# Weights of the first stage split by transfers from GpSimd: rounding by a cast, the remainder by an add onto the negative

### What is the reference?

```python
xn = rmsnorm(x, norm_mix_pre)
proj = xn @ w_in                       # q, k, v, o, gates i and f, u (2 x 1024), merge gates (2 x 1024)
h = mlstm(q, k, v, ig, lf, C, n, m)    # matrix memory, 4 heads x 256, chunkwise
ya = (rmsnorm_heads(h) * sigmoid(o)) @ w_proj_a
yb = silu(layernorm(causal_dwconv(glu(u)))) @ w_proj_b + b_proj_b
mix = (sigmoid(ga) * ya + sigmoid(gb) * yb) @ w_out
x = x + rmsnorm(mix)
up = causal_dwconv(rmsnorm(x) @ w_up)
x = x + rmsnorm((gelu(up_1) * up_2) @ w_down)
```

### What does the change do?

It concerns the tiles 3 to 64 of w_in, 62 in all. Tiles 0 to 2 and everything after w_in are made as before.

- GpSimd issues a transfer that casts tile n from memory straight into `fhi` (`whole` on GpSimd, raises `w_cast`). It waits for the same `grp_done` as SP's load did, and SP's load is left out.
- ScalarE, at the place of its rounding copy, waits for `w_cast` and writes `flo` = -`fhi` (`minus`).
- GpSimd waits for that and issues a second transfer of the same tile from memory, which is added onto `flo` (`rest` on GpSimd, `accum_op`), so that `flo` = weight - `fhi`. It raises one of two semaphores `w_acc`, by the parity of n.
- TensorE waits for `w_acc` in place of `w_lo`. VectorE's subtraction is left out.
- GpSimd's loop over the steps becomes a loop over the slots, with the pow of a step in its slot, and then, at a tile's end, the adding transfer of the tile after the next and the casting transfer of the one after that.
- To free semaphores, `xc_out` is counted on `c_sto` and `ft_out` on `m_sto`, with the counts shifted. Counts of `w_in` and `w_lo` are shifted where tiles no longer raise them.

```diff
+BY_POOL = [sum(1 for i in range(3, N_IN) if i % 3 == s) for s in range(3)]
+N_BY_DVE = 3
+LO0 = N_IN - N_BY_DVE
+ACC_IN = [16 * sum(1 for i in range(N_BY_DVE, n + 1) if i % 2 == n % 2) for n in range(N_IN)]
...
@@ block.sync
                     sp.wait_ge(grp_done, s + 1)
-                    weights(tile + 3)
+                    if tile + 3 >= N_IN:
+                        weights(tile + 3)
                     tile += 1
...
                     sp.wait_ge(xc_set, j + 1)
-                    sp.dma_start(scr_xc[j], cs[j % 2][:, :]).then_inc(xc_out[j % 2], 16)
+                    sp.dma_start(scr_xc[j], cs[j % 2][:, :]).then_inc(c_sto[j % 2], 16)
...
@@ block.gpsimd
-            for i in range(len(STEPS)):
-                p = i % 2
-                pool.wait_ge(dsm, 5 * i + 5)
-                pool.tensor_tensor(sm[p][:, 6:7], sm[p][:, 4:5], eps[:, 1:2], ALU.pow).then_inc(rs_set, 1)
+
+            def whole(n):
+                pool.dma_start(fhi[n % 3][:, :], wts[n]).then_inc(w_cast, 16)
+
+            def rest(n):
+                pool.wait_ge(w_hi, n + 1)
+                pool.dma_start(flo[n % 3][:, :], wts[n], accum_op=ALU.add).then_inc(w_acc[n % 2], 16)
+
+            tile = 0
+            for s in range(NS):
+                i = step_at(s, 1)
+                if i is not None:
+                    p = i % 2
+                    pool.wait_ge(dsm, 5 * i + 5)
+                    pool.tensor_tensor(sm[p][:, 6:7], sm[p][:, 4:5], eps[:, 1:2], ALU.pow).then_inc(rs_set, 1)
+                if is_last(s) and SLOTS[s][0][0] not in ("mu", "var"):
+                    tile += 1
+                    if N_BY_DVE <= tile + 1 < N_IN:
+                        rest(tile + 1)
+                    if N_BY_DVE <= tile + 2 < N_IN:
+                        pool.wait_ge(grp_done, s + 1)
+                        whole(tile + 2)
...
@@ block.tensor
                     if c == 0:
-                        pe.wait_ge(w_lo, n + 1)
+                        if n < N_BY_DVE:
+                            pe.wait_ge(w_lo, n + 1)
+                        else:
+                            pe.wait_ge(w_acc[n % 2], ACC_IN[n])
...
@@ block.scalar
+            def minus(n):
+
+                act.wait_ge(w_cast, 16 * (n + 1 - N_BY_DVE))
+                act.activation(flo[n % 3][:, :], fhi[n % 3][:, :].bitcast(F32), ACT.Copy, scale=-1.0).then_inc(w_hi, 1)
...
                 if is_last(s) and kind not in ("mu", "var"):
-                    if n + 2 >= 3:
+                    if N_BY_DVE <= n + 2 < N_IN:
+                        minus(n + 2)
+                    elif n + 2 >= N_IN:
                         whole(n + 2)
                     n += 1
...
@@ block.vector
                 if s and is_last(s - 1) and SLOTS[s - 1][0][0] not in ("mu", "var"):
-                    if n + 2 >= 3:
+                    if n + 2 >= N_IN:
                         rest(n + 2)
                     n += 1
```

More of the change, by code:

```diff
@@ L136 @@
 CONV0, CONV_SLOTS = 11, 18
+BY_POOL = [sum(1 for i in range(3, N_IN) if i % 3 == s) for s in range(3)]
+C_STORED = 32 * KB // 2
+N_BY_DVE = 3
+LO0 = N_IN - N_BY_DVE
+ACC_IN = [16 * sum(1 for i in range(N_BY_DVE, n + 1) if i % 2 == n % 2) for n in range(N_IN)]
 def taps_at(s):
@@ L214 @@
 DH_W = FB // 2 * P
-W_DOWN = (16 * FB, 16 * (N_RING // 3))
+W_DOWN = (16 * FB, 16 * (N_RING // 3 - BY_POOL[0]))
 N_DN = N_STR + (FB - N_PLAIN) * len(PAIR)
@@ L444, in build @@
         w_lo = sem("w_lo")
+        w_cast = sem("w_cast")
+        w_acc = [sem(f"w_acc{s}") for s in range(2)]
         grp_done = sem("grp_done")
@@ L490, in build @@
         xc_set = sem("xc_set")
-        xc_out = [sem(f"xc_out{s}") for s in range(2)]
         csq_sq = sem("csq_sq")
@@ L550, in build @@
         y_half = sem("y_half")
-        ft_out = sem("ft_out")
         y_sto = [sem(f"y_sto{s}") for s in range(2)]
@@ L649, in _ @@
                     for j in range(2):
-                        sp.wait_ge(c_sto[j], 32 * KB // 2)
+                        sp.wait_ge(c_sto[j], C_STORED)
                         sp.dma_start(cs[j][:, :], scr_c[j]).then_inc(cs_in[j], 16)
@@ L654, in _ @@
                     sp.wait_ge(xc_set, j + 1)
-                    sp.dma_start(scr_xc[j], cs[j % 2][:, :]).then_inc(xc_out[j % 2], 16)
+                    sp.dma_start(scr_xc[j], cs[j % 2][:, :]).then_inc(c_sto[j % 2], 16)
                     if j + 2 < KB:
                         sp.wait_ge(csq_sq, j + 1)
-                        sp.wait_ge(xc_out[j % 2], 16 * (j // 2 + 1))
+                        sp.wait_ge(c_sto[j % 2], C_STORED + 16 * (j // 2 + 1))
                         sp.dma_start(cs[j % 2][:, :], scr_c[j + 2]).then_inc(cs_in[j % 2], 16)
@@ L661, in _ @@
                     for j in range(2):
-                        sp.wait_ge(xc_out[j], 16 * KB // 2)
+                        sp.wait_ge(c_sto[j], C_STORED + 16 * KB // 2)
                 for j in range(KB):
@@ L800, in _ @@
                     sp.wait_ge(ft_set, 2 * FB)
-                    sp.dma_start(ffn_tail, ftail[:, :]).then_inc(ft_out, 16)
+                    sp.dma_start(ffn_tail, ftail[:, :]).then_inc(m_sto, 16)
                 if c and m == 3:
@@ L807, in _ @@
             sp.wait_ge(y_sto[1], 32)
-            sp.wait_ge(ft_out, 16)
-            sp.wait_ge(m_sto, 16)
+            sp.wait_ge(m_sto, 32)
             for j in range(2):
@@ L984, in _ @@
             for n in range(KB):
-                pe.wait_ge(w_lo, PB0 + n + 1)
+                pe.wait_ge(w_lo, PB0 + n + 1 - LO0)
                 for c in range(NC):
@@ L992, in _ @@
             for n in range(KB):
-                pe.wait_ge(w_lo, PA0 + n + 1)
+                pe.wait_ge(w_lo, PA0 + n + 1 - LO0)
                 for c in range(NC):
@@ L1024, in _ @@
                     if m not in seen:
-                        pe.wait_ge(w_lo, WO0 + m + 1)
+                        pe.wait_ge(w_lo, WO0 + m + 1 - LO0)
                 else:
@@ L1044, in _ @@
                     pe.wait_ge(plain_set, PLAIN_EVAC[q - 6])
-                pe.wait_ge(w_lo, lo_of(j, 1))
+                pe.wait_ge(w_lo, lo_of(j, 1) - LO0)
                 if (j, t) == (0, 0):
@@ L1102, in _ @@
                             pe.wait_ge(o_log, 8)
-                    pe.wait_ge(w_lo, lo_of(j, A_TURN[prod]))
+                    pe.wait_ge(w_lo, lo_of(j, A_TURN[prod]) - LO0)
                     if j == N_PLAIN and prod in (5, 6, 7, 4):
@@ L1141, in _ @@
                     if k % (FB // 2) == 0:
-                        pe.wait_ge(w_lo, N_WLO + 2 * n + k // (FB // 2) + 1)
+                        pe.wait_ge(w_lo, N_WLO + 2 * n + k // (FB // 2) + 1 - LO0)
                     if m == 0:
@@ L1160, in whole @@
             def whole(n):
-                act.wait_ge(w_in[n % 3], 16 * (n // 3 + 1))
+                act.wait_ge(w_in[n % 3], 16 * (n // 3 + 1 - (n >= N_IN) * BY_POOL[n % 3]))
                 act.activation(fhi[n % 3][:, :], fraw[n % 3][:, :], ACT.Copy).then_inc(w_hi, 1)
+            def minus(n):
+                act.wait_ge(w_cast, 16 * (n + 1 - N_BY_DVE))
+                act.activation(flo[n % 3][:, :], fhi[n % 3][:, :].bitcast(F32), ACT.Copy, scale=-1.0).then_inc(w_hi, 1)
             act.preload_act_table_set("natural_log_exp_and_others")
```

### What does the profiler show before the change?

The page is one execution under the profiler, slowest core; times in us unless marked ns, Lnnn a source line. Parts: engine busy times, 40 slices in busy tenths (PEclk is TensorE's granted clock), DMA queues, the critical chain, the costliest instruction groups (busy, mean ns, idle before and its releaser), DMA issues.

```text
span 1973.9 us, 30733 instructions
## 1 busy us (share of the span) xinstructions
PE 1945.8 (99%) x12807; PEld 1922.5 (97%) x12807; DVE 1267.3 (64%) x1653; ACT 773.5 (39%) x1417; POOL 23.5 (1%) x59
## 2 busy tenths in 40 slices
PE   9999999999999999999999998999999999999997
PEld 8999999999999999999999998999999999899997
DVE  6886777776777754353444446977767767645363
ACT  5322222322323234463122345654544544635342
POOL 0000000000000000000000000000000000000000
PEclk9999999999999999999999999999999999999999
DMA  3221112112111334556431304122212212555554
GB/s 132 65 73 48 50 47 86 55 53 91 55 55 55 113 111 155 193 175 220 170 133 43 136 26 144 59 78 88 77 67 87 78 66 96 195 197 201 197 180 156
DMA packets 90138, 212.61 MB, mean 108 GB/s; under 512 B 15372, under 2 KB 50572, under 8 KB 90000
## 3 DMA queue, kind: packets, MB, share of 16 engines
q1 hardware_dynamic: 90000, 210.64, 31.7%
HBM read 160.24 MB, written 50.37 MB: 107 GB/s over the span
## 4 chain that ended last, share of the span: by engine, by line
PE 93%; DVE 4%; ACT 1%; issue 1%; DMA 1%; SPq 0%; POOL 0%; DVEq 0%; ACTq 0%; POOLq 0%
PE ps L853 18%; PE ps L855 18%; PE ps L854 18%; PE ps L1112 7%; PE ps L1113 7%; PE ps L1114 7%; PE ps L1146 4%; PE ps L1147 4%; PE ps L1148 4%; PE ps L924 2%; PE ps L921 1%; PE ps L904 1%; PE ps L901 1%; PE ps L922 1%; DVE glo L2159 0%
## 5 line engine op out<-in xcount | busy, mean ns | idle before, releaser
L853 PE MATMUL ps<-rx,fhi 128*128 128x364 f32 (+2 forms) x1776 | 593.6, 334 | 0.0
L855 PE MATMUL ps<-rx,flo 128*128 128x364 f32 (+2 forms) x1776 | 579.6, 326 | 0.0
L854 PE MATMUL ps<-rx,fhi 128*128 128x364 f32 (+2 forms) x1776 | 579.4, 326 | 0.0
L853 PEld LDWEIGHTS ps<-rx,fhi 128*128 128x128 f32 x1776 | 334.1, 188 | 1.9 <-issue 0.2
L854 PEld LDWEIGHTS ps<-rx,fhi 128*128 128x128 f32 x1776 | 334.1, 188 | 1.5
L1847 DVE SCALAR_TENSOR_TENSOR cacc<-glub,pars,cacc 128x1118 f32<-128x1118 f32 x240 | 331.6, 1382 | 5.6
L855 PEld LDWEIGHTS ps<-rx,flo 128*128 128x128 f32 x1776 | 333.8, 188 | 0.0
L1146 PE MATMUL ps<-ghi,dhi 128*128 128x384 f32 (+1 forms) x528 | 173.7, 329 | 4.2 <-DVE glo L2159 3.4
L1148 PE MATMUL ps<-ghi,dlo 128*128 128x384 f32 (+1 forms) x528 | 172.6, 327 | 0.0
L1147 PE MATMUL ps<-glo,dhi 128*128 128x384 f32 (+1 forms) x528 | 172.6, 327 | 0.0
L2152 DVE TENSOR_TENSOR dlo<-draw,dhi 128x1408 fp32r<-128x1408 f32 x48 | 77.7, 1625 | 123.1 <-ACT dhi L1564 123.1
(11 more groups left out here) (272 smaller groups left out, 3970.0 us busy)
## 6 DMA issues: line engine op xcount, KB each, us to landing
fraw<-wts SPq DMA_DIRECT2D x84, 512.0 KB, 3.7
draw<-wdn SPq DMA_DIRECT2D x48, 704.0 KB, 4.2
uraw<-wts SPq DMA_DIRECT2D x44, 512.0 KB, 4.3
scr_g<-cva SPq DMA_DIRECT2D x22, 512.0 KB, 2.6
graw<-scr_g SPq DMA_DIRECT2D x43, 192.0 KB, 4.1
fx<-x SPq DMA_DIRECT2D x8, 544.0 KB, 8.3
scr_ga<-spl SPq DMA_DIRECT2D x8, 544.0 KB, 5.1
scr_gb<-spl SPq DMA_DIRECT2D x8, 544.0 KB, 4.7
```

Source lines behind the costliest of these rows:

```text
L853: pe.matmul(b, hi[:, w], src[:, his[k], cols], start=(k == 0), stop=False)
L854: pe.matmul(b, hi[:, w], src[:, los[k], cols], start=False, stop=False)
L855: mm = pe.matmul(b, lo[:, w], src[:, his[k], cols], start=False, stop=(k == KB - 1))
```

### How long did it take before?

| | |
|---|---|
| median of 3 runs | 1977.46 us (1976.04 to 1978.02) |
| the profiled execution | 1975.72 us |
| its span, first to last instruction | 1973.9 us |
| mean granted clock of TensorE | 0.996 |
| first stage (w_in and mLSTM) | from the start to about 919 us |
| tiles of w_proj_b, w_proj_a, w_out | about 919 to 1240 us |
| up-projection, down-projection | the rest |

### What was predicted before the run?

TensorE, busy 1945.8 of 1973.9 us, bounds the kernel. 7.8 (first stall) + 2.7 (clock) + 3.9 (crowded tiles) - 1.2 (VectorE's gain) = 13.2 us, carried to the median: 1990.7 us, range 1978 to 2040.

### Did it help?

Run time went up by 0.51%.

| | before | after |
|---|---|---|
| median, us | 1976.75 | 1988.66 |
| lowest to highest, us | 1975.72 to 1978.02 | 1985.44 to 1990.06 |
| profiled execution, us (its span) | 1975.72 (1973.9) | 1985.44 (1983.3) |
| VectorE busy, us | 1267.3 | 1198.6 |
| HBM read, MB | 160.24 | 192.75 |

The changed kernel is slower: the ratio is 1.0051, 95% interval 1.0039 to 1.0063, or 11.9 us. Measured twice more beside the kernel before, it was 8.5 and 10.4 us slower (1.0042, 1.0026 to 1.0057; 1.0053, 1.0038 to 1.0068). The forecast was 1990.7.

The account below looks back on a forecast made before the run.

Parts of the forecast that it names:

- What bounds it: Stage of w_in: TensorE is the bound, so relieving VectorE, ScalarE or SP's queue returns at most about 3 us.
- The prices: GpSimd's transfers of 512 KB: casting one 5.0 us (3.7 to 7.2), accumulating one 7.2 us (3.7 to 10.4).
- The first tile: Tile 3, near 54 us, has no lead: TensorE stalls 7.8 us (3.0 to 13.2), plus 2.7 us of clock.
- C + A - 4.4: TensorE's stall at tile 3 in us, C being the casting transfer's time and A the accumulating transfer's: 7.8.
- The clock behind it: After the stall at tile 3 the granted clock falls to 0.50, adding 2.7 us.
- Ordinary tiles: Later tiles outside the crowded stretch leave the accumulating transfer 10.4 to 10.6 us; at 7.2 us it is hidden.
- tile 4's cast is hidden: Tile 4's casting transfer, queued behind tile 3's accumulating one on GpSimd, is covered by some 7 us.
- the first rival: Accumulating transfers over about 10.4 us stall tile after tile; at 12 us, 60 us lost, 2038 us; above 2010, 22%.
- The crowded tiles: Tiles at 804 and 861 us, DMA queues full: late accumulating transfers cost 1.9 + 2.0 = 3.9 us (0 to 8.4).
- one subtraction less shortens the wait for `wt`: TensorE's 2.3 us wait between 800 and 905 us, after LayerNorm sums: gain of 1.2 us (0 to 2.3).
- The quick transfers: Rival: GpSimd's transfers as quick as plain ones, 3.7 us each, first stall 3.0, total 1978.2 to 1980.5 us; 13%.
- The lock: VectorE operations taking both ports keep GpSimd from writing descriptors, taking the accumulating transfer to 8.6 or 10.0 us.

Follow-up runs that it names:

- the kernel with the middle alone: Only tiles 4 to 49 from GpSimd, tile 3 and tiles 50 to 64 as in the kernel before: 1977.09 us against 1977.15, 1.0001.
- the kernel that keeps TensorE at work: The changed kernel plus six matmuls into an unused PSUM bank ahead of TensorE's wait for tile 3: 1980.95 us; again, 1981.50 us.
- the kernel with this stall alone: Tiles 3 to 49 from GpSimd, tiles 50 to 64 as in the kernel before: 1985.32 us against 1977.61, 1.0037.
- the late tiles alone: Tiles 50 to 64 from GpSimd, tiles 3 to 49 as in the kernel before: 1981.00 us, 1.0014 of the kernel before.
- the kernel without the add: The changed kernel with each tile's second transfer a plain cast onto `flo`, not adding, outputs not the reference's: 1981.78 us.
- tile 3 spared: The changed kernel with tile 3 made the old way, only tiles 4 to 64 from GpSimd: 1983.59 us, 1.0033 of the kernel before.

### Why was the prediction right, and where it was off?

- **What bounds it.** Right: 46 us less of VectorE's work in the middle (the kernel with the middle alone) moved the time by nothing.
- **The prices.** The cast was taken at 5.0 us and took 4.1 at tile 3; the add was taken at 7.2, a load and a store in a row, and took 5.5 there and 5.9 in the median. The add was the mis-sized term: it costs a casting transfer plus 1.8 us, not a load and a store. The Trainium skill's page "DMA: Bandwidth & Descriptors", anatomy section, made an estimate of 3.2 us for the cast: the trace has 4.1 with nothing queued ahead. The Trainium skill's page "Collectives: The Full Stack", section on the fold count, puts the price of an add in its second source read, an estimate of 1.2 us more: the trace has 1.8 more. Both estimates lie below the measurement, which decides.
- **The first tile.** Right in mechanism: C + A - 4.4 with the measured 4.1 and 5.5 is 5.2, and the wait was 5.54 (forecast 7.8). The clock behind it cost 2.2 (forecast 2.7), shown by the kernel that keeps TensorE at work. 7.7 us together, shown by the kernel with this stall alone; the forecast was 10.5.
- **Ordinary tiles.** Right: 46 of them cost nothing (within 1.8 us, by the interval), and doubling the add brings down the cover. That tile 4's cast is hidden held, though it took 6.3 us behind tile 3's add. The working of the first rival was incomplete: it counted the add against 10.4 us and left the cast queued behind it out. What one add of 12 us would cost was not run.
- **The crowded tiles.** The sum had 3.9 us from late remainders and 1.2 us back from VectorE, net 2.7; the late tiles alone cost 3.4 in the median (1.0 to 4.5 by the interval). The size held, and partly by luck, as the reasons held only in part. The remainders were late by 0.7 to 4.7 us in all, by trace. But "one subtraction less shortens the wait for `wt`" was the wrong step. VectorE's write of `wt` came no earlier (818.95 us with the late tiles alone, 818.76 before), and the wait shrank because TensorE was already late by its wait for `flo`. In the kernel without the add, where no `flo` is late, the wait is 1.7; whether VectorE's missing subtraction gives that 0.6 is not shown. In the execution traced with the late tiles alone the two waits together, 2.0, are no more than the 2.3 of before, where the sum had 1.9 less 1.2. That same wait goes with the subtractions still there when SP no longer issues plain loads of the weights, and it grows to 6.0 us where the reload stands behind both of GpSimd's transfers. The prediction looked at who waits for the new transfers, and not at whose transfers wait beside them; and it put the clock behind the late waits at nothing, where it fell behind the 2.4 us and the 6.0 us. The Trainium skill's page "DMA: Bandwidth & Descriptors", section "Issuing engines are not separate DMA queues", says that transfers of all engines run on the same 16 DMA engines and interleave; the 8.38 us reload agrees with it. That the two transfers ahead of it are the cause is inferred from the order of issue in the traces and from the kernels without late tiles, whose wait for `wt` is 2.3 to 3.1 us; no run moved these two alone. The executions in the middle of the spread have no trace, so what makes up the 3.4 us of the median is open.
- **The rivals.** The quick transfers needed C + A below 8.3: it was 9.6. GpSimd's issues took 0.85 to 0.90 us for each of the 62 adds and 0.72 to 1.18 us for the casts, so none shows a wait of a whole 1.38 us tap of VectorE. The lock told of in the Trainium skill's page "SBUF — State Buffer", section on the two sides, doesn't show here either.
- **The sum.** Two errors went against each other: 2.8 us too much for the first tile and 0.7 too little for the late ones make +11.1, beside the forecast of +13.2 to the median and the measured +8.5 to +11.9.

### What carries over to other kernels?

Work taken from an engine that isn't the bound pays nothing, and moving it to transfers puts two landing times where one instruction stood: look first at the tile that has no lead, since its lateness is paid in full and with the clock behind it. Count a new transfer twice, once for who waits for it and once for whose transfers run beside it; where the DMA engines are three quarters busy, the second can cost more, and it differs between executions with the order in which the transfers happen to be issued. A wait that shrinks is no gain if another has grown just ahead of it. Undoing the change by range (first tile, middle, last tiles) separated the costs better than any trace of the whole.

### What did the runs show of the hardware?

- 512 KB from GpSimd land in 4.0 us as a plain load, 4.1 as a cast with nothing ahead, 4.8 as a cast behind a cast, 6.6 behind an add, and 5.9 as an add onto SBUF (medians, but for the 4.1).
- A stall of TensorE of 5.5 us was followed by some 5 us at a granted clock of 0.50; with six matmuls inside it the clock stayed at 1.00. Of shorter waits, one of 2.4 us was followed by 0.50 (876 to 878 us, tile 3 spared), one of 3.1 us was not (1.00 from 824 to 836 us, first stall alone).
- With the late tiles read twice, executions of one kernel lay 7 us apart (1976.54 to 1983.69); with the middle tiles alone 3 us. The kernel before too lay 6 us apart in two measurements (1975.82 to 1981.55 beside the first of these, 1975.50 to 1981.75).
